# A hybrid decoder step on one core: the mixer's front in another order, and the scan's two input products on different row groups

### What is the reference?

```python
def token_mixer(x, ...):
    h = rmsnorm(x, norm_g)
    proj = h @ w_in                       # (320 tokens x 1024) @ (1024 x 6656), f32
    q, f_raw, i_in, o_gate, u, gate_a, gate_b = jnp.split(proj, IN_SPLITS, axis=-1)
    f = lb + (1.0 - lb) * jax.nn.sigmoid(f_raw)
    o, s_hg_new = hgrn2_recurrence(q * HG_SCALE, 1.0 - f, i_in, jnp.log(f), s_hg)
    o = o * lax.rsqrt(jnp.mean(o * o, axis=-1, keepdims=True) + RMS_EPS) * onorm_g
    y_a = (o * jax.nn.silu(o_gate)) @ w_branch_a
    y_s5, s_re_new, s_im_new = s5_branch(u, ...)       # below
    z = jax.nn.gelu(y_s5) @ w_glu + b_glu
    za, zg = jnp.split(z, 2, axis=-1)
    merged = sigmoid(gate_a) * y_a + sigmoid(gate_b) * za * sigmoid(zg)
    return merged @ w_out, s_hg_new, s_re_new, s_im_new

def s5_branch(u, ...):                    # 32 groups of 16 inputs and 64 complex states
    bu_re = jnp.einsum('gpc,blgc->lbgp', bb_re, u)
    bu_im = jnp.einsum('gpc,blgc->lbgp', bb_im, u)
    # complex diagonal recurrence over the tokens, then y = Re(C h) + d * u

def hier_moe(h, ...):                     # top-1 group, then top-2 experts of 8; 32 experts
    for e in range(N_EXPERTS):
        hid = jax.nn.silu(t @ w_gate[e]) * (t @ w_up[e])
        y = y + combine[:, e:e + 1] * (hid @ w_down[e])
```

### Which lines change?

The front: the transfers of the inputs are issued in another order, the three input tiles share one reciprocal square root, the transposes of the S5 parameters stand among `f0`'s projections, `front(1)` begins one projection later, and the S5 steps stand at the places of `S5_AT`: none between projections 14 and 19, and after nearly every projection from 27 to 33. `wa0` gets a slot of its own in memory that the mixer's tiles give back. The imaginary input product reads rows 32 to 64 away from the real one's: from `u2`, a copy of `uT` with swapped halves that ScalarE makes once in four S5 steps, and from weights whose halves are swapped as they are built. The sample tokens' masked values (`vm`) are made for half as many columns, and the two products that read them (L648) contract 32 rows each, at different rows, where both contracted 64.

```diff
@@ -62,9 +62,12 @@
 UNITS = ["u", "f0", "q0", "v0", "q1", "f1", "v1", "o0", "o1", "gb0", "gb1", "za", "zg", "ga0", "wa0",
          "ga1", "wa1", "wo0", "wo1"]
 MIX_SLOTS = 3
-SLOT = {u: n % MIX_SLOTS for n, u in enumerate(UNITS)}
-TURN = {u: n // MIX_SLOTS for n, u in enumerate(UNITS)}
-USED = [sum(SLOT[u] == s for u in UNITS) for s in range(MIX_SLOTS)] + [1] * 5
+EXTRA = 3
+IN_ROTATION = [u for u in UNITS if u != "wa0"]
+SLOT = {u: n % MIX_SLOTS for n, u in enumerate(IN_ROTATION)} | {"wa0": EXTRA}
+TURN = {u: n // MIX_SLOTS for n, u in enumerate(IN_ROTATION)} | {"wa0": 0}
+LOADED = [sum(SLOT[u] == s for u in UNITS) for s in range(8)]
+USED = [LOADED[s] + (s >= MIX_SLOTS) for s in range(8)]
 RING = [3, 4, 5, 6, 7, 0, 1, 2]
 RN = len(RING)
@@ -85,7 +88,8 @@
     front = lambda g: [[("kn", g, i) for i in range(3)], [("sc", g, i) for i in range(3)],
                        [("ds", g, 0), ("ds", g, 1)], [("ds", g, 2), ("ds", g, 3)]]
     steps = [("xt", i, h) for i in range(3) for h in range(2)]
-    steps += proj("u")[0:2] + [("params",)] + proj("u")[2:] + proj("f0") + [("h0",), ("bt", 0), ("bt", 1), ("ct", 0), ("ct", 1)]
+    steps += [("params",)] + proj("u") + proj("f0")[0:1] + [("h0",), ("bt", 0), ("bt", 1), ("ct", 0), ("ct", 1)] + \
+        proj("f0")[1:] + [("u2", 0)]
     main = proj("q0", "v0", "q1", "f1", "v1", "o0", "o1", "gb0", "gb1")
     behind = {p: [] for p in main}
     behind[("proj", "q0", 0)] += [("log", 0)]
@@ -98,7 +102,7 @@
     behind[("proj", "v1", 0)] += [("log", 1)]
     behind[("proj", "v1", 1)] += [("exp", 1)]
     behind[("proj", "v1", 2)] += [("decay", 1)]
-    for p, x in zip(proj("o0"), front(1)):
+    for p, x in zip(proj("o0")[1:], (front(1)[0], front(1)[1], front(1)[2] + front(1)[3])):
         behind[p] += x
     for p, x in zip(proj("o1", "gb0"), heads(1)):
         behind[p] += x
@@ -117,12 +121,9 @@
     t = 0
     for n, p in enumerate(main):
         steps += [p] + behind[p]
-        if t <= T5 and n == S5_FIRST + (len(main) - 4) * t // T5:
-            steps += [("bu", t)] * (t < T5) + [("sy", t - 1)] * (t > 0)
+        if n in S5_AT:
+            steps += [("bu", t)] * (t < T5) + [("u2", t // 4 + 1)] * (t % 4 == 3 and t < T5 - 1) + [("sy", t - 1)] * (t > 0)
             t += 1
-    while t <= T5:
-        steps += [("bu", t)] * (t < T5) + [("sy", t - 1)] * (t > 0)
-        t += 1
     for j in range(KD):
         steps += [("proj", "zg", j), ("proj", "za", j)]
     steps += [("states",)]
@@ -132,7 +133,7 @@
     return steps
-S5_FIRST = 1
+S5_AT = (2, 4, 6, 8, 10, 12, 14, 19, 21, 23, 25, 27, 28, 30, 31, 32, 33)
 STEPS = schedule()
...
@@ -229,7 +230,7 @@
         osq = part(106.25, NT)
         vn = part(108, 3 * W4, "p (t n) -> p t n", t=3)
         kn = part(114, 3 * W4, "p (t n) -> p t n", t=3)
-        vm = part(120, NB * P, "p (b v) -> p b v", rows=NS_TOK, b=NB)
+        vm = part(120, 4 * P, "p (b v) -> p b v", rows=NS_TOK, b=4)
         rows84 = part(108, P)
         braw = part(108.5, 2 * T5 * CG, "p (r t c) -> p r t c", r=2, t=T5)
...
@@ -424,21 +428,23 @@
         def _(sp):
             for i, (t0, n) in enumerate(TOK):
                 sp.dma_start(h2[0:n, i, :], x_tok[i]).then_inc(x_in[i], 16)
-                if i == 0:
-                    sp.dma_start(grow, bcast_rows(a["norm_mix_g"][0], P)).then_inc(gmix_in, 16)
-
-            def small_parameters():
-                dm = lambda dst, src: sp.dma_start(dst, src).then_inc(small_in, 16)
-                dm(rows84[16:24, :], a["hgrn_onorm_g"][0])
-                dm(rows84[76:84, :], a["norm_ffn_g"][0].rearrange("(k p) -> k p", p=P))
-                dm(rows84[24:40, :], a["b_glu"][0].rearrange("(h k) -> h k", k=P))
-                dm(rows84[40:44, :], a["s5_d"][0].rearrange("(h k) -> h k", k=P))
+            sp.dma_start(grow, bcast_rows(a["norm_mix_g"][0], P)).then_inc(gmix_in, 16)
+
+            def s5_parameters():
+                dm = lambda dst, src: sp.dma_start(dst, src).then_inc(s5_in, 16)
                 for r, nme in enumerate(("s5_b_re", "s5_b_im")):
                     dm(braw[:, r], a[nme][0].rearrange("(t q) s c -> (q s) t c", q=2))
                 for r, nme in enumerate(("s5_c_re", "s5_c_im")):
                     dm(craw[:, r], a[nme][0].rearrange("(t g) c s -> (g c) t s", t=4))
                 for r, nme in enumerate(("state_s5_re", "state_s5_im")):
                     dm(h0rows[:, r], a[nme][0].rearrange("b (t q) s -> (b t) (q s)", q=2))
+
+            def mixer_tiles_free():
+
+                for h in range(4):
+                    sp.wait_ge(st_out[h], 2 * 16)
+                sp.wait_ge(S["out_done"], 32)
+                sp.wait_ge(S["o_final"], HEADS)
             def late_parameters():
@@ -457,10 +463,12 @@
             for n, u in enumerate(UNITS):
                 if TURN[u]:
                     sp.wait_ge(used[SLOT[u]], TURN[u])
+                if u == "wa0":
+                    mixer_tiles_free()
                 sp.dma_start(ring[SLOT[u]].rearrange("p (k n) -> p k n", k=4 if u in ("za", "zg") else KD),
                              unit_src(u)).then_inc(full[SLOT[u]], 16)
                 if u == "u":
-                    small_parameters()
+                    s5_parameters()
                 if u == "v0":
                     for h in range(2):
                         sp.dma_start(stt_[h], sthg[:, h, :, :].rearrange("b k v -> k b v")).then_inc(
@@ -468,10 +476,6 @@
                 if u == "wa1":
                     late_parameters()
-            for h in range(4):
-                sp.wait_ge(st_out[h], 2 * 16)
-            sp.wait_ge(S["out_done"], 32)
-            sp.wait_ge(S["o_final"], HEADS)
             for q in range(NQ):
                 if q == 1:
                     sp.wait_ge(S["ids_ready"], 1)
...
@@ -593,11 +598,14 @@
                         pe.wait_ge(S["u_done"], 4)
                         pe.wait_ge(S["bdcd"], 8)
                         s5_waited = True
-                    for r, key in enumerate((("bur", t), ("bui", t))):
-                        wait_emptied(pe, key)
-                        j = 32 * (t % 4)
-                        is_filled(mm(bank(key, NT), btr[j:j + 32, r, t // 4, :], uT[j:j + 32, t // 4, :],
-                                     start=True, stop=True), key)
+                    pe.wait_ge(S["u2_done"], 2 * (t // 4 + 1))
+                    wait_emptied(pe, ("bur", t))
+                    wait_emptied(pe, ("bui", t))
+                    j, j2 = 32 * (t % 4), 32 * ((t + 2) % 4)
+                    is_filled(mm(bank(("bur", t), NT), btr[j:j + 32, 0, t // 4, :], uT[j:j + 32, t // 4, :],
+                                 start=True, stop=True), ("bur", t))
+                    is_filled(mm(bank(("bui", t), NT), btr[j2:j2 + 32, 1, t // 4, :], u2[j2:j2 + 32, :],
+                                 start=True, stop=True), ("bui", t))
                 elif kind == "sy":
                     t = st[1]
                     key = ("y5", t // 4)
@@ -645,8 +653,9 @@
                     _, g, h, i = st
                     wait_emptied(pe, st)
                     pe.wait_ge(S["vm_done"], GH * g + h + 1)
-                    is_filled(mm(bank(st), kn[0:NS_TOK, 2, h * P:(h + 1) * P],
-                                 vm[:, 4 * i:4 * i + 4, :].rearrange("p b v -> p (b v)"), start=True, stop=True), st)
+                    r = 32 * i
+                    is_filled(mm(bank(st), kn[r:r + 32, 2, h * P:(h + 1) * P],
+                                 vm[r:r + 32, :, :].rearrange("p b v -> p (b v)"), start=True, stop=True), st)
                 elif kind == "o":
                     _, g, h = st
                     wait_emptied(pe, st)
...
@@ -928,13 +937,17 @@
             dm(rows84[44:60, :], a["s5_lambda_re"][0].rearrange("(t q) s -> t (q s)", q=2))
             dm(rows84[60:76, :], a["s5_lambda_im"][0].rearrange("(t q) s -> t (q s)", q=2))
             dm(ldt[:, :], bcast_rows(a["s5_log_dt"][0], P))
+            dm(rows84[16:24, :], a["hgrn_onorm_g"][0])
+            dm(rows84[24:40, :], a["b_glu"][0].rearrange("(h k) -> h k", k=P))
+            dm(rows84[40:44, :], a["s5_d"][0].rearrange("(h k) -> h k", k=P))
+            dm(rows84[76:84, :], a["norm_ffn_g"][0].rearrange("(k p) -> k p", p=P))
             act.wait_ge(S["consts"], 1)
-            for i, (t0, n) in enumerate(TOK):
-                act.wait_ge(x_in[i], 16)
-                if i:
-                    act.wait_ge(S["ss_done"], i)
-                ac(junk[0:n, :], h2[0:n, i, :], ACT.Square, accum_out=ss[0:n, i:i + 1]).then_inc(S["ss_done"], 1)
+            act.wait_ge(x_in[0], 16)
+            link(ac(junk, h2[:, 0, :], ACT.Square, accum_out=ss[:, 0:1]))
+            act.wait_ge(x_in[2], 16)
+            link(ac(junk[0:NS_TOK], h2[0:NS_TOK, 2, :], ACT.Square, accum_out=ss[0:NS_TOK, 2:3]))
+            act.sem_inc(S["ss_done"], 1)
             for st in STEPS:
                 kind = st[0]
                 if kind == "xt":
@@ -1022,6 +1035,14 @@
```

(61 more changed lines are left out.)

### What does the profiler show before the change?

How to read it: one execution, slowest core, us unless ns; L and a number is a source line. 1 busy time by engine, 2 the same in 40 slices (tenths; PEclk the granted TensorE clock), 3 DMA queues, 4 the chain that set the end, 5 groups by cost and what they waited for, 6 DMA issues and landing times.

```text
span 1005.2 us, 11153 instructions
## 1 busy us (share of the span) xinstructions
PE 832.9 (83%) x4194; PEld 452.1 (45%) x4194; DVE 401.4 (40%) x1032; ACT 154.7 (15%) x239; POOL 166.2 (17%) x331
## 2 busy tenths in 40 slices
PE   3987999986999999899998957576695769898784
PEld 2653566633666567567455413123141324242321
DVE  4539886568884732111157512022120204131124
ACT  3120122452125221000032000000000000000001
POOL 1286863614830210000000000000000000000000
PEclk9998998896997999999997978789797979898998
DMA  8530331322413130423938999999999999999992
GB/s 260 201 101 34 134 99 60 126 65 83 127 31 126 30 145 14 174 87 108 353 149 334 431 430 425 427 427 431 427 427 427 426 427 427 427 428 428 427 410 76
DMA packets 67470, 255.52 MB, mean 254 GB/s; under 512 B 13540, under 2 KB 31576, under 8 KB 56536
## 3 DMA queue, kind: packets, MB, share of 16 engines
q1 hardware_dynamic: 51208, 246.74, 61.0%
q10 hardware_dynamic: 16208, 8.05, 2.9%
HBM read 248.61 MB, written 6.18 MB: 253 GB/s over the span
## 4 chain that ended last, share of the span: by engine, by line
PE 58%; DMA 30%; DVE 7%; issue 2%; SPq 1%; ACT 1%; POOL 0%; DVEq 0%; ACTq 0%; PEldq 0%
PE bank L584 26%; DMA arena<-in_w_exp_up_dram 10%; DMA arena<-in_w_exp_gate_dram 10%; DMA arena<-in_w_exp_down_dram 9%; PE bank L821 8%; PE bank L698 3%; PE bank L838 3%; PE bank L577 2%; PE bank L666 2%; PE bank L599 2%; PE bank L648 1%; PE bank L609 1%; PE bank L610 1%; PE bank L804 1%; DMA arena<-in_w_branch_a_dram 1%
## 5 line engine op out<-in xcount | busy, mean ns | idle before, releaser
L584 PE MATMUL bank<-arena 128*128 128x320 f32 x960 | 283.0, 455 | 7.4 <-DMA arena<-in_w_branch_a_dram 4.1
L584 PEld LDWEIGHTS bank<-arena 128*128 128x128 f32 x960 | 189.3, 200 | 98.1 <-issue 26.9
L821 PE MATMUL bank<-arena 128*32 128x512 f32 x1152 | 154.9, 699 | 92.8 <-DMA arena<-in_w_exp_gate_dram 66.6
L821 PEld LDWEIGHTS bank<-arena 128*32 128x32 f32 x1152 | 44.8, 126 | 195.9 <-issue 194.2
L1849 DVE TENSOR_TENSOR arena<-bank,arena 128x512 f32<-128x512 f32 (+1 forms) x54 | 37.3, 691 | 225.6 <-PE bank L804 224.6
L838 PE MATMUL bank<-arena 128*32 128x512 f32 x576 | 67.1, 618 | 12.6 <-DMA arena<-in_w_exp_down_dram 9.2
L791 PE MATMUL bank<-arena 128*128 128x128 f32 (+1 forms) x384 | 68.2, 308 | 0.0
L791 PEld LDWEIGHTS bank<-arena 128*128 128x128 f32 (+1 forms) x384 | 52.2, 188 | 21.2 <-issue 6.7
L838 PEld LDWEIGHTS bank<-arena 128*32 128x32 f32 x576 | 19.8, 113 | 53.9 <-issue 43.9
L804 PE MATMUL bank<-arena 128*128 128x512 f32 (+1 forms) x108 | 42.4, 609 | 0.9 <-ACT arena L1174 0.9
L1891 DVE TENSOR_TENSOR arena<-bank,arena 128x512 f32<-128x512 f32 x9 | 9.5, 1058 | 80.0 <-issue 80.0
(11 more groups left out here) (360 smaller groups left out, 911.7 us busy)
## 6 DMA issues: line engine op xcount, KB each, us to landing
arena<-in_w_exp_gate_dram SPq DMA_DIRECT2D x32, 2048.0 KB, 22.0
arena<-in_w_exp_up_dram SPq DMA_DIRECT2D x32, 2048.0 KB, 23.1
arena<-in_w_exp_down_dram SPq DMA_DIRECT2D x29, 2048.0 KB, 20.1
arena<-in_w_in_dram SPq DMA_DIRECT2D x13, 2048.0 KB, 8.7
arena<-in_w_exp_down_dram SPq DMA_DIRECT2D x12, 512.0 KB, 18.8
out_hg_s_dram<-arena ACTq DMA_DIRECT2D x8, 512.0 KB, 3.2
arena<-in_w_glu_dram SPq DMA_DIRECT2D x2, 2048.0 KB, 7.9
arena<-in_w_branch_a_dram SPq DMA_DIRECT2D x2, 2048.0 KB, 8.8
```

What stands on the lines that cost most here:

```text
L584: last = mm(bank(st, NT), w[:, k, j * P:(j + 1) * P], act[:, k, :], start=k == 0, stop=k == kt - 1)
L821: last = mm(ps[b][g * CAP:(g + 1) * CAP, :], xT[:, k, g * CAP:(g + 1) * CAP], w, start=k == 0, stop=k == KD - 1)
```

### How long did it take before?

| what | value |
|---|---|
| time, median of 3 runs | 1005.46 us (1003.68 to 1010.54) |
| the profiled execution's own time, and its span | 1007.23 us, 1005.2 us |
| TensorE busy, VectorE busy | 832.9 us (83%), 401.4 us (40%) |
| mean granted TensorE clock | 0.909 |
| last of the three input tiles scaled by VectorE, first projection | 18.16 us, 21.22 us |
| DMA rate from 600 to 800 us | 427 GB/s |
| VectorE on one S5 step, from its first operation (L1589) to the last of its copies (L1619) | 228.66 us to 237.1 us |
| TensorE busy in 200 to 250 us, with the granted clock | 38.21 us of 50, 0.81 |
| TensorE busy in 350 to 400 us, with the granted clock | 49.70 us of 50, 1.00 |

### What was predicted before the run?

TensorE was taken to set the pace up to about 480 us, with the experts' weights streaming behind at 427 GB/s. Terms 9 + 11 + 3 + 5 + 9 - 8 = 29 us gave 976 us, range 962 to 989.

### Did it help?

The edit saved 2.9% of the run time.

The changed kernel takes 977.7 us (975.4 to 978.1, 4 runs) where the kernel before takes 1004.6 us (1003.7 to 1010.5): a ratio of 0.9706, with the 95% interval 0.9675 to 0.9736. (This ratio is not the quotient of the two medians, which is 0.9732 and lies inside the interval. The profiled execution took 978.1 us, with a span of 976.3 us and a mean granted TensorE clock of 0.912 (0.909 before).

What follows compares the result with a forecast made beforehand.

Steps and rivals of the forecast that it cites:

- The end of the mixer passes the gain on: Experts' weight stream starts when the mixer's last units are used, so the mixer's gain should reach the end nearly whole.
- The waits on the scan's step: Around 225 to 238 us, TensorE's waits of 7.0 and 4.8 us on the S5 step mostly go: 11 us gained.
- 8 us of new ones at the end: Projections 27 to 33: crowded S5 steps, with GpSimd's part and the gelu before zg, bring back 8 us of waits.
- The earlier parameters of the scan: Earlier S5 parameters shorten the gap between 70 and 95 us: 5 us gained.
- The start: One square root for three input tiles ends TensorE's waits for the scaled input about 3 us sooner.
- The load of wa0: TensorE waits 9.2 us for wa0 in za's slot; its own slot loads it while zg and za run: 9 us.
- The row groups: In pairs of small matmuls only the middle two records overlap: 0.3 us in 16 and 0.5 in 8 pairs, 9 us.
- the step that TensorE sets the pace there: Up to about 480 us TensorE was taken to set the pace.

### Why the total was right and several of its terms were not

**The main cause** of the 27 us, the largest part that runs show, is the new order of the mixer's front: the scan's steps at other places together with the second half's front one projection later. Put alone into the kernel before, these two take it from 1006.1 to 996.3 us, a ratio of 0.9901; with the old places put back, the changed kernel rises from 977.7 to 990.8 us. In the kernel before, TensorE waited 20.8 us for VectorE and GpSimd (7.0 and 4.8 us of it around 225 to 238 us, where VectorE computes the second half's decays). With the two changes it waits 9.3 us for them, and 1.2 us for ScalarE: 10.3 us less, against 9.8 us of time. Each needs the other: the places alone bring 4.8 us and leave a new wait of 5.5 us at the second half's first transposes, which wait for VectorE; without the shift this wait is back in the changed kernel with 4.6 us, and it takes 982.3 us. So 10 to 13 us are the order's; the rest is made of smaller parts, which follow.

**The end of the mixer passes the gain on.** The prediction said that the stream of the experts' weights starts as early as the mixer lets it, so that the gain reaches the end nearly whole. It does: the output matmuls start 28.7 us earlier and the span is 28.9 us shorter.

**The waits on the scan's step, taken as 11 us gone and 8 us of new ones at the end.** The mechanism was right. The waits of 7.0 and 4.8 us are gone, and the new waits for GpSimd are 9.0 us in the changed kernel. The net of 3 us was too small, as two waits at 83 to 89 us (1.3 us for VectorE and 5.4 us for GpSimd) go too when the first scan step stands one projection later.

**The earlier parameters of the scan, taken as 5 us for the gap between 70 and 95 us.** This step had the wrong cause: those two waits are gone as well with only places and shift in the kernel before, where the parameters come as late as before.

**The start, taken as 3 us.** The first projection begins at 19.3 us instead of 21.2 us, so 1.9 us. Start and earlier parameters were not run by themselves. By difference, the changed kernel with both pairs of matmuls put back takes 981.6 us and the kernel before with only places and shift 996.3 us; of these 14.7 us some 6 us are the slot of `wa0`, and some 9 us are left, in place of the 8 us foreseen for start and parameters together. The traces of these two show 3.2 us of it where the first scan step begins (77.8 us against 81.0 us), and still 3.2 us at the tenth step (258.7 against 261.9 us). Another 1.6 us come in by the eleventh step, without a shown cause, and 2.7 us between the thirteenth and the fourteenth. These last belong to a part of the change that the prediction had put at nothing: GpSimd's building of the scan's tables is spread over the steps in another way. With the old spread GpSimd is still at it when VectorE works on the twelfth step, two of VectorE's operations take 1.32 and 1.38 us in place of 0.48 and 0.38 us, and TensorE then waits 3.8 us for GpSimd in place of 1.6 us. This is read from the two traces and was not run by itself.

**The load of wa0 (the first half of the HGRN2 branch's output matrix), taken as 9 us.** This step failed in its reading: the row of 9.2 us in the chain that ended last is the transfer, and in the first half of it TensorE still computed projections of `ga0`; the list of waits has 4.1 us. With `wa0` back in the old slot the changed kernel takes 983.6 us, 5.9 us more. The part beyond 4.0 us goes with the clock: granted 0.81 around the wait, 1.00 before it, and the next 96 records take 28.7 us in place of 26.1 us.

**The row groups, taken as 9 us because only the middle two of four matmul records of a pair could overlap.** This mechanism was wrong, and so was the step that TensorE sets the pace there, so that its saved time reaches the end; the two errors have opposite directions. The records of the two products start within 0.01 us of each other, and a pair falls from 1.27 to 0.73 us, the sample tokens' from 1.91 to 1.06 us: 15.4 us of TensorE's time. The Trainium skill's page "TensorE: Matmul & The Clock Gate", in its part "Part 3: Packing small matmuls — row/col tiling", has matmuls on different row groups start about 4 ns apart; the trace agrees as far as its hundredths of a us tell, with starts 0.01 us apart or less. But of 15.4 us only about 4 reach the end. With both pairs put back the changed kernel takes 981.6 us, 3.8 us more; the row groups alone take the kernel before from 1007.8 to 1004.0 us, a ratio of 0.9953 (0.994 to 0.9966). In that run the waits for VectorE and GpSimd grew from 20.8 to 29.6 us: where each step also needs VectorE's and GpSimd's part, a quicker matmul only arrives earlier at the wait. The Trainium skill's page "TensorEngine Tiling (Array Packing)", section "PSUM Bottleneck", says that tiling speeds up TensorE but not the evacuation of PSUM, and that the copies out of PSUM may become the bottleneck after a fourfold speedup. The pairs here became less than twice as fast, and the waits for VectorE's reads of PSUM grew already: from 2.3 to 5.5 us where the sample tokens' products are read, and from 8.3 to 10.0 us at the scan's input pair. The run to run spread of the changed kernel's variants, up to 6.4 us, leaves the single pairs' shares open.

The errors cancelled: 5 us too much for the row groups and 3 us too much for `wa0` stood against some 7 us too little for the order of the steps. That 976 us came so close to 977.7 us was in good part luck.

### What carries over to other kernels?

Before a small matmul is made faster, look at what TensorE does next: where it waits for VectorE behind it, the saved time turns into a longer wait. Moving steps of a long dependent chain out of the stretch in which the other engines are full brought more than taking the small matmuls down to some 0.57 of their time, but a step moved away must not let the next dependent one arrive too early, so places are to be moved together and checked by the list of waits. A transfer's row in the chain isn't the wait for it; the wait is in the list of waits or the idle column, and what it costs is that plus the matmuls behind it at the lower clock.

### What did the runs show of the hardware?

f32 matmuls of two products on different row groups are recorded as two records each, and the records pair off: first with first (77.54 us both), second with second (77.91 and 77.92 us), so that a single pair already runs in 0.58 of the time (0.73 against 1.27 us). A wait of 4.0 us of TensorE was followed by records that took 10% longer (28.7 against 26.1 us for 96), with a granted clock of 0.81 in the 15 us around it. In the kernel before, the stretch from 220 to 240 us, with TensorE busy for 8.2 of 20 us, was granted a clock of 0.64. Two of VectorE's operations on 128x320 f32 took 1.32 and 1.38 us beside GpSimd's work on a 128x512 table, and 0.48 and 0.38 us without it.
